# Dilated attention: every second double's logits start from bias and mask written by VectorE

### Which function is being tuned?

```python
DIL_PATTERNS = ((128, 1), (512, 4), (2048, 16)); BAND = BLK = 128; NEG = -1e30
def dilated_branch(q, k, v, rel_bias, dil):
    ...   # keys gathered by stride dil; each block of 128 queries sees its own and the previous block of keys
    logits = einsum('bnqrhe,bnkrhe->bnrhqk', qs, kb) * (E ** -0.5)
    bias = rel_bias[t5_bucket(maximum(j, 0) * dil)]      # j: distance in strided keys
    valid = (j >= 0) & (j <= BAND) & (key_pos >= 0)
    logits = where(valid, logits + bias, NEG)
    m = max(logits); e = exp(logits - m); s = sum(e)
    o = einsum('bnrhqk,bnkrhe->bnqrhe', e, vb) / s
    lse = m + log(s)
...
    wts = softmax(stack(lses), axis=0)                   # over the three patterns
    o_dil = sum(wts[..., None] * stack(outs), axis=0)
```

### What does the change do?

A double is "seeded" if its number within the layer is even and at least 2. For a seeded double VectorE copies bias and mask, bf16, from `biasM` into the two PSUM banks as f32 (one `tensor_copy` of 128x1024 elements, 128x768 where the first block is left out), and the query-key products add to what stands there. TensorE's two unit-matrix products are left out there, and its logits wait for the copy (`v_seed`) in place of the exponential; the copy waits for the exponential of double g-2. That is 37 of the 76 doubles of a layer, 74 in all. In VectorE's program the copy of double j stands behind everything that belongs to double j-1, among it a `mix`. Pair 0 and 2 have seeded doubles at even j, pairs 1 and 3 at odd j. In unseeded doubles the unit-matrix products stay; there they now always cover 512 columns (before: 384 where the first block is left out).

```diff
--- before.py
+++ after.py
@@ -60,6 +60,7 @@
 
 DOUBLES = _att_doubles()
 NDB = len(DOUBLES)
+NDB_LAYER = 4 * NDB
 N16 = 4
 
 
@@ -72,6 +73,14 @@
 CHUNK_END = [j for j, d in enumerate(DOUBLES) if _unit_ends(*d)]
 
 PROJ_AT = [2, 4, 6, 8, 10, 12, 14, 16]
+
+
+def seeded(g):
+    return g % NDB_LAYER % 2 == 0 and g % NDB_LAYER >= 2
+
+
+def seeds_before(g):
+    return sum(seeded(i) for i in range(g))
 
 
 
@@ -297,6 +306,7 @@
 
     o_zero, o_one = S("o_zero"), S("o_one")
     v_k0 = S("v_k0")
+    v_seed = S("v_seed")
     v_one, v_vst, v_dq, v_dk, v_amix = S("v_one"), S("v_vst"), S("v_dq"), S("v_dk"), S("v_amix")
     v_est, v_h, v_hid, v_sgm, v_ple = S("v_est"), S("v_h"), S("v_hid"), S("v_sgm"), S("v_ple")
 
@@ -580,7 +590,9 @@
             def logits(pr, j):
                 b = l * 4 + pr
                 g = b * NDB + j
-                if g >= 2:
+                if seeded(g):
+                    nc.tensor.wait_ge(v_seed, seeds_before(g + 1))
+                elif g >= 2:
                     nc.tensor.wait_ge(a_exp, g - 1)
                 if pr == 0 and j == 0:
                     nc.tensor.wait_ge(a_q0, (l + 1) * 4)
@@ -597,10 +609,11 @@
                     nc.tensor.wait_ge(v_dk, (l * 3 + pr) * 12)
                 c, kind = DOUBLES[j]
                 lo = 128 if (kind == 0 and c == 0) else 0
-                for hh in range(2):
-                    nc.tensor.matmul(bank(2 * (g % 2) + hh)[:, lo:512], lhsT=ident[:, :],
-                                     rhs=biasM[:, kind, 2 * pr + hh, :].unsqueeze(1).to_broadcast([128, (512 - lo) // 128, 128]),
-                                     start=True, stop=False, skip_group_check=True)
+                if not seeded(g):
+                    for hh in range(2):
+                        nc.tensor.matmul(bank(2 * (g % 2) + hh), lhsT=ident[:, :],
+                                         rhs=biasM[:, kind, 2 * pr + hh, :].unsqueeze(1).to_broadcast([128, 4, 128]),
+                                         start=True, stop=False, skip_group_check=True)
                 for i in range(lo // 128, 4):
 
                     for hh in range(2):
@@ -1385,8 +1398,19 @@
                                 in0=bank(4 + (pr * 8 + unit) % 3)[up, :].rearrange("p (r b a) -> p a b r", b=4, r=4),
                                 in1=rs[up, k % 2, :].rearrange("p (r b a) -> p a b r", b=4, r=4), op=ALU.mult).then_inc(v_amix, 1)
 
+            def seed(pr, j):
+
+                g = (l * 4 + pr) * NDB + j
+                c, kind = DOUBLES[j]
+                lo = 1 if (kind == 0 and c == 0) else 0
+                nc.vector.wait_ge(a_exp, g - 1)
+                v.tensor_copy(out=PP[g % 2][:, :].rearrange("p (h i q) -> p h i q", h=2, i=4)[:, :, lo:4, :],
+                              in_=biasM[:, kind, 2 * pr:2 * pr + 2, :].unsqueeze(2).to_broadcast([128, 2, 4 - lo, 128])).then_inc(v_seed, 1)
+
             for pr in range(4):
                 for j in range(NDB):
+                    if seeded((l * 4 + pr) * NDB + j):
+                        seed(pr, j)
                     if pr < 3 and j in PROJ_AT:
                         project(pr + 1, PROJ_AT.index(j))
                     for hh in range(2):
```

### What did one profiled run look like?

How to read it: one execution, slowest core, us unless ns; L and a number is a source line. 1 busy time by engine, 2 the same in 40 slices (tenths; PEclk the granted TensorE clock), 3 DMA queues, 4 the chain that set the end, 5 groups by cost and what they waited for, 6 DMA issues and landing times.

```text
span 1908.7 us, 32126 instructions; the slowest of 8 cores (1902.8 to 1908.7 us)
## 1 busy us (share of the span) xinstructions
PE 1826.0 (96%) x11728; PEld 887.0 (46%) x11728; DVE 836.6 (44%) x1101; ACT 956.7 (50%) x1566; POOL 102.5 (5%) x110
## 2 busy tenths in 40 slices
PE   5999999899999999999999999999999999999998
PEld 2444455444444444444544454545444444444444
DVE  4557644374330055106574684433833202550075
ACT  7457666775420144016864586667654102440175
POOL 2000000000000000011020000000000000001100
PEclk9999999999999999999999999999999999999999
DMA  9803422743554555664353023257145445456522
GB/s 225 137 1 45 101 51 63 132 135 55 77 80 67 81 74 79 99 96 80 135 128 67 4 43 100 51 101 186 53 67 84 72 67 88 67 86 103 92 86 111
DMA packets 156120, 165.32 MB, mean 87 GB/s; under 512 B 55200, under 2 KB 141376, under 8 KB 155712
## 3 DMA queue, kind: packets, MB, share of 16 engines
q0 software_dynamic: 89584, 93.97, 33.7%
q1 hardware_dynamic: 66384, 69.30, 11.9%
HBM read 234.15 MB, written 23.07 MB: 135 GB/s over the span
## 4 chain that ended last, share of the span: by engine, by line
PE 81%; ACT 7%; issue 6%; DVE 4%; DMA 2%; ACTq 0%; DVEq 0%; SPq 0%; POOL 0%; POOLq 0%
PE pp L338 41%; PE pp L753 22%; PE pp L696 4%; PE pp L576 3%; PE pp L642 2%; ACT ebf L1015 1%; ACT rs L1025 1%; PE pp L601 1%; DMA wbV<-w_in 1%; PE pp L538 1%; PE pp L614 1%; ACT rs L1027 1%; PE pp L649 1%; PE pp L521 1%; PE pp L680 1%
## 5 line engine op out<-in xcount | busy, mean ns | idle before, releaser
L1442 DVE SCALAR_TENSOR_TENSOR hidT<-pp,sqr 128x512 bf16<-128x512 f32 x256 | 173.8, 689 | 413.6 <-ACT sqr L1109 413.4
L1109 ACT ACTIVATE sqr<-pp 128x512 f32<-128x512 f32 x256 | 150.8, 595 | 219.8 <-PE pp L338 188.8
L1128 ACT COPY fbuf<-pp 128x512 f32<-128x512 f32 x64 | 37.3, 583 | 388.2 <-PE pp L753 388.2
L753 PE MATMUL pp<-wbA,hidT 128*128 128x512 bf16 x1024 | 224.9, 379 | 0.0
L753 PE MATMUL pp<-wbB,hidT 128*128 128x512 bf16 x1024 | 224.3, 379 | 0.0
L338 PE MATMUL pp<-x2T,wbB 128*128 128x512 bf16 x1024 | 223.6, 379 | 0.0
L338 PE MATMUL pp<-x2T,wbA 128*128 128x512 bf16 x1024 | 223.6, 379 | 0.0
L338 PEld LDWEIGHTS pp<-x2T,wbB 128*128 128x128 bf16 x1024 | 100.2, 98 | 120.8
L338 PEld LDWEIGHTS pp<-x2T,wbA 128*128 128x128 bf16 x1024 | 100.2, 98 | 120.8
L753 PEld LDWEIGHTS pp<-wbB,hidT 128*128 128x128 bf16 x1024 | 100.0, 98 | 119.9
L753 PEld LDWEIGHTS pp<-wbA,hidT 128*128 128x128 bf16 x1024 | 99.8, 98 | 118.5
(11 more groups left out here) (155 smaller groups left out, 2341.1 us busy)
## 6 DMA issues: line engine op xcount, KB each, us to landing
h<-x SPq DMA_DIRECT2D x32, 512.0 KB, 11.8
wbA<-w_mlp_in POOLq DMA_DIRECT2D x16, 1024.0 KB, 10.2
wbB<-w_mlp_in POOLq DMA_DIRECT2D x16, 1024.0 KB, 9.9
wbA<-w_mlp_out POOLq DMA_DIRECT2D x16, 1024.0 KB, 9.4
wbB<-w_mlp_out POOLq DMA_DIRECT2D x16, 1024.0 KB, 9.4
Vn<-v_natural SPq DMA_DIRECT2D x16, 768.0 KB, 6.0
h_between<-h SPq DMA_DIRECT2D x16, 512.0 KB, 2.7
h<-h_between SPq DMA_DIRECT2D x16, 512.0 KB, 13.3
```

The lines of the kernel that those rows point to most:

```text
L753: ins = nc.tensor.matmul(bank(OB[tt]), lhsT=hidT[:, blk * 8 + fc, tt * 128:(tt + 1) * 128], rhs=wb[:, fc, :], start=(blk == 0 and fc == 0) ...
L1109: act_(out=sqr[:, q % 2, :], in_=bank(HB[q % 4]), func=AF.Square).then_inc(a_hsq, 1)
L1128: nc.scalar.copy(out=fbuf[:, tt, ch * 512:(ch + 1) * 512], in_=bank(OB[tt])).then_inc(a_fb, 1)
L1442: v.scalar_tensor_tensor(out=hidT[:, fb * 4 + q // 2, (q % 2) * 512:(q % 2 + 1) * 512], in0=bank(HB[q % 4]), scalar=0.0, in1=sqr[:, q % 2, ...
```

### What were the times without the change?

| | before |
|---|---|
| time, median of 3 runs | 1909.94 us (1909.02 to 1910.36) |
| span of the profiled execution (slowest core) | 1908.7 us |
| spans of the eight cores | 1902.8 to 1908.7 us |
| PE busy | 1826.0 us (96%) |
| VectorE (DVE) busy | 836.6 us (44%) |
| ScalarE (ACT) busy | 956.7 us (50%) |
| share of the chain that ended last | PE 81%, ACT 7%, issue 6%, DVE 4%, DMA 2% |
| core 3, 250 to 290 us: PE, DVE, ACT busy | 37.79, 16.99, 25.98 of 40 us |
| core 3, 330 to 370 us: PE, DVE, ACT busy | 34.19, 11.74, 34.34 of 40 us |

### Did it help?

Run time went up by 6.1%.

| | before | changed |
|---|---|---|
| time | 1909.91 us (median) | 2027 us, 1.0614 times before (95% interval 1.0599 to 1.0629) |
| span of the profiled execution | 1908.7 us | 2026.5 us |
| PE busy / not busy | 1826.0 / 82.7 us | 1838.3 / 188.2 us |
| TensorE at half its clock (granted clock 0.5), slowest core | 29 us | 160 us |
| VectorE busy | 836.6 us | 923.5 us |

The change makes the kernel 117 us slower. From its first to its last mix the stage of layer 0 is 59 us longer (204.97 us, before 145.80) and that of layer 1 60 us (206.28 us, before 145.94).

The account below looks back on a forecast made before the run. TensorE bounds pairs 0 to 2, ScalarE nearly pair 3; late copies make a longer chain. Even pairs 25 us, odd 37, pair changes about 5, less 3 at the start: +64 us, 1968 us, range 1930 to 1990.

Parts of the forecast that it names:

- a sum of +64 us: Whole kernel: 25 us even pairs, 37 us odd pairs, about 5 us pair changes, less 3 us at pair 0's start.
- The copy behind the mix: Pairs 0 and 2, second mix: 1.2 us copy waits for mix, query-key products start at 277.3, not 275.05, 2.2 us late.
- The delay recurs in a loop: Chain through ScalarE, VectorE and TensorE, per chunk: 2.1 us in even pairs, about 2.6 in pair 1, 3.5 in pair 3.
- The change of pair: Where one pair gives way to the next: about 5 us in total claimed for the six changes.
- TensorE bounds the stage in pairs 0 to 2: Dilated stages: TensorE the bound there; 74 seeded doubles at 0.53 us each remove 39 us of its work.
- the rival of 1871 us: Copies find VectorE free as mix drifts out of the way; whole 39 us come back, 1871 us; chance of faster 0.07.

### Why the direction was right and the size half of what was measured

**What the change does to the time.** Forecast were 1968 us and a sum of +64 us; the kernel takes 2027 us. It is 6.1% slower, 117 us, because VectorE takes its instructions in order and the copies of bias and mask stand behind late work: behind the mix, which waits for ScalarE's inverse of the sums, and behind the casts of a projection, which wait for TensorE. With the same 74 copies moved ahead of the mixes the kernel took 1916.6 us, and with them ahead of the casts too 1909.3 us, 1.0002 times the kernel before (0.9992 to 1.0011). Nothing of the 117 us is left. The Trainium skill states the rule in "TensorE: Matmul & The Clock Gate", section "Architectural detail: the array is 16× 32×32, not 1× 128×128": the queues of ScalarE and VectorE are strictly first in, first out. By that rule, the traces agree: the copy of double 9 in pair 1 needed nothing but an exponential that had ended at 289.03 us, and started at 293.03 us, when the mix ahead of it was through.

**The copy behind the mix: right.** The forecast was that the copy takes 1.2 us, starts when the mix ends, and delays the query-key products by 2.2 us in pair 0 and by 1.8 us behind a first mix. It takes 1.21 us; in pair 0 the products start 2.41 us after the mix began (before: 0.03 us in the same place of pair 1), and behind a first mix 2.31 us in place of 0.51 us, 1.8 us late.

**The delay recurs in a loop: right, but too small.** The forecast was +2.1 us per chunk in pairs 0 and 2, +2.6 in pair 1, +3.5 in pair 3. Measured in layer 0: on average +3.1 us in pairs 0 and 2, +4.2 us in pair 1, +3.9 us in pair 3. Over the eight steps inside the pairs of a layer that is 21 us forecast and 29 us measured. One omission is the cast of the next pair's queries (0.69 us), which stands between second mix and copy in pair 1. The other is the clock: behind many of the pauses TensorE ran at half speed, and the projection in the loop took up to 3.18 us in pair 1, not 1.90. Where useless products in the pauses held the clock up, a step of pair 0 took 11.9 us, just what 9.73 + 2.1 gives, and 13.2 us without them.

**The change of pair: the step that failed.** The sum gave "about 5 us at the six changes of pair", beside the first chunk behind each, in all some 11 us per layer (2.6 + 2.1 + 3.5 for the chunks, 2.5 for the changes). The trace of layer 0 shows 31 us: from the second mix of a pair's third chunk to that of the next pair's first chunk it takes 37.96, 28.41 and 28.91 us, where it was 23.35, 23.39 and 17.55 us. This is 20 of the 27 us per layer that were missed. The 5 us had no row behind them: the doubles there were never followed one by one. At the change to pair 1 a copy behind a mix makes TensorE wait 4.97 us, the projection then takes 3.60 us at half speed, and the next copy stands behind that projection's three casts. Casts were left out of the argument altogether: with only those copies kept that have no mix ahead of them (17 of 37 per layer) the kernel was still 0.7% slower than before the change, with a wait of 3.50 us behind three casts.

**"The whole 39 us come back" as the best case: wrong.** The forecast said that TensorE bounds the stage in pairs 0 to 2 (it is busy 37.79 of 40 us there), and counted the work of the removed products by the 0.53 us between two starts. With the copies ahead of the mixes and cut to 0.19 us, so that bias and mask are left out, what is gone from PE's busy time is about 30 us and not 39 (1795.4 us against 1826.0 on core 3), and the kernel is 0.9968 times the one before, 6 us. A loop of cast, projection, end of the unit, two inverses, two exponentials and mix takes 9.49 us there, and took 9.74 us before. It has no unit-matrix product in it, so inside the pairs their removal turned into waiting: 0.79 us ahead of the projection, where it was 0.17 us. At the change to pair 1 that kernel still lost time to a copy behind casts (a wait of 3.00 us). So the rival of 1871 us was not reached by any kernel here; that no order of the copies can reach it is argued from the loop, not shown.

**The clock.** The granted clock was at half, 1.2 of 2.4 GHz, for 160 us of the slowest core, against 29 us before. 140 of the 160 us lie in the dilated stages, and there each such stretch began in a wait of TensorE for a copy or behind one. The work that ran at half speed made PE busy 51 us longer than its instructions are worth. Bringing 83 us of this time back to the full clock with 216 useless products took only 6 us off the kernel (1.0583 against 1.0614), as part of what they gave was lost by holding copies up. A rule of the Trainium skill ("TensorE: Matmul & The Clock Gate", section "HAM oscillation — how this bites in real kernels") takes the cost as the throttled time times (1 - 1.2/2.4); an estimate by it for the 131 us more is 65 us, and for those 83 us 41 us. Measured were 6 us, with the useless products in the way. In a step of pair 0, where they held little up, they took 1.3 us off. How much of the 117 us the clock carries is not settled beyond that: it is part of the cost of the late copies, since with the copies moved ahead the half-speed time falls to 45 us along with the loss.

### What carries over to other kernels?

Before work moves to an engine with room on average, write down what stands ahead of each new instruction in that engine's program and what that waits for; a 1.2 us copy behind an instruction that is itself the end of a long chain costs that chain's time on every round, and its place can be worth more than its length (here 117 us against 14 us, the length's worth with the copies ahead of the mixes). Follow the irregular stretches row by row as well, the changes from one part to the next, not only the steady one. And a busy share of 96% doesn't make an engine the bound: find the loop by following one chunk's rows from release to release, and see whether the instruction to be removed is in it.

### What did the runs show of the hardware?

- VectorE's copy of 128x1024 elements from bf16 in SBUF to f32 in PSUM takes 1.23 us, 1.20 ns for each of the 1024 columns; a 512-column cast out of PSUM takes 0.68 us. The copy of 128x32 takes 0.19 us.
- Behind some of TensorE's pauses the granted clock fell to half: after a wait of 4.97 us eight 512-column products took 3.60 us, at the full clock 1.90 us. Not every pause did this: after one of 2.15 us (at 294.39 us) the eight products took 1.90 us.
- Products that add to what another engine wrote into PSUM gave the right sums in the full kernels here. The Trainium skill ("PSUM — Partial Sum Buffer", section "The four PSUM rules") says that this hangs on bits which earlier products have set, and no run here tests it.
